# Stick-breaking attention on pairs of neighbouring keys, with the output projection summed over four head pairs

**Profiler page.** One profiled execution on the slowest core, in us unless ns is written; L12 is line 12 of the kernel. 1 busy time (PEld: TensorE's weight loads), 2 busy tenths in 40 slices (PEclk: granted clock), 3 DMA queues, 4 the chain that ended last, 5 costly groups with the idle time before them and its releaser, 6 DMA issues.

```text
span 1657.2 us, 24005 instructions; the slowest of 8 cores (1652.2 to 1657.2 us)
## 1 busy us (share of the span) xinstructions
PE 1218.5 (74%) x6496; PEld 495.5 (30%) x6496; DVE 1060.8 (64%) x2035; ACT 971.1 (59%) x1475; POOL 83.7 (5%) x87
## 2 busy tenths in 40 slices
PE   0325777768778677978978978978988988887663
PEld 0102233323333143333333333332333333332220
DVE  0636567676644667777767776766766766765543
ACT  1122311111111538959969968968968968968892
POOL 1010011121110000000000000000000000000000
PEclk9667788989899689989999997997997998998786
DMA  8974127153040000002002002002002002000224
GB/s 181 257 196 117 51 59 156 55 118 97 1 64 1 1 1 1 1 1 33 1 1 33 1 1 33 2 1 33 1 1 33 1 1 33 1 1 1 51 64 89
DMA packets 24862, 73.43 MB, mean 44 GB/s; under 512 B 2080, under 2 KB 2080, under 8 KB 24736
## 3 DMA queue, kind: packets, MB, share of 16 engines
q1 hardware_dynamic: 17824, 50.92, 11.3%
q0 software_dynamic: 6912, 20.97, 8.4%
HBM read 84.47 MB, written 8.39 MB: 56 GB/s over the span
## 4 chain that ended last, share of the span: by engine, by line
PE 53%; DVE 18%; issue 10%; ACT 10%; DMA 4%; SPq 2%; POOL 1%; DVEq 1%; ACTq 0%; POOLq 0%
PE ps L490 11%; PE ps L450 9%; PE ps L517 7%; PE ps L524 7%; PE ps L538 5%; DMA scratch_sb<-modT 4%; PE ps L550 4%; PE ps L499 4%; DVE xT_sb L859 3%; PE ps L505 3%; ACT scratch_sb L652 3%; ACT scratch_sb L668 2%; PE ps L412 2%; DVE scratch_sb L848 2%; PE ps L393 2%
## 5 line engine op out<-in xcount | busy, mean ns | idle before, releaser
L659 ACT ACTIVATE scratch_sb<-ps 128x1024 bf16<-128x1024 f32 (+2 forms) x320 | 296.0, 925 | 60.4 <-PE ps L550 55.9
L883 DVE TENSOR_TENSOR scratch_sb<-scratch_sb 128x512 bf16<-128x512 bf16 (+1 forms) x512 | 206.8, 415 | 186.7 <-ACT scratch_sb L652 154.8
L668 ACT ACTIVATE scratch_sb<-scratch_sb 128x1024 bf16<-128x1024 bf16 (+2 forms) x320 | 306.7, 959 | 0.0
L652 ACT ACTIVATE scratch_sb<-ps 128x512 bf16<-128x512 f32 (+1 forms) x512 | 279.8, 614 | 36.2 <-PE ps L524 35.4
L517 PE MATMUL ps<-scratch_sb,cst_sb 128*128 128x512 bf16 (+3 forms) x576 | 215.0, 375 | 69.4 <-ACT scratch_sb L652 62.9
L524 PE MATMUL ps<-scratch_sb,cst_sb 128*128 128x512 bf16 (+3 forms) x640 | 235.2, 380 | 2.6 <-ACT scratch_sb L652 1.6
L490 PE MATMUL ps<-xn_sb,wch_sb 128*128 128x512 bf16 x768 | 182.1, 382 | 9.3 <-DVE wch_sb L809 7.5
L859 DVE SCALAR_TENSOR_TENSOR xT_sb<-ps,mod_sb,xT_sb 128x512 f32<-128x512 f32 x256 | 177.6, 735 | 4.3 <-PE ps L505 3.8
L538 PE MATMUL ps<-scratch_sb 128*64 128x512 bf16 (+3 forms) x640 | 138.1, 398 | 52.1 <-DVE scratch_sb L883 46.1
L450 PE MATMUL ps<-xn_sb,wch_sb 128*128 128x512 bf16 x512 | 130.5, 410 | 42.2 <-DVE xn_sb L707 25.8
L716 DVE SCALAR_TENSOR_TENSOR xT_sb<-ps,mod_sb,xT_sb 128x512 f32<-128x512 f32 x128 | 91.1, 747 | 102.5 <-PE ps L413 101.6
(11 more groups left out here) (76 smaller groups left out, 1169.3 us busy)
## 6 DMA issues: line engine op xcount, KB each, us to landing
scratch_sb<-modT SPq DMA_DIRECT2D x64, 512.0 KB, 5.0
xT_sb<-xT SPq DMA_DIRECT2D x4, 2048.0 KB, 32.2
wch_sb<-wB POOLq DMA_DIRECT2D x16, 512.0 KB, 9.4
outT<-xT_sb SPq DMA_DIRECT2D x4, 2048.0 KB, 12.7
wch_sb<-wA POOLq DMA_DIRECT2D x8, 512.0 KB, 16.0
scratch_sb<-wA POOLq DMA_DIRECT2D x8, 512.0 KB, 13.2
wo_sb<-wBo POOLq DMA_DIRECT2D x8, 256.0 KB, 10.5
wo_sb<-wAo POOLq DMA_DIRECT2D x4, 256.0 KB, 20.9
```

Source lines behind the costliest of these rows:

```text
L652: e.activation(out=Pb[:, p2, hh, c0:TT], in_=ps[:, 2 + hh, c0:TT], func=AF.Exp, scale=-1.0).then_inc(s_P, 1)
L659: e.activation(out=Eb[:, u % NE, :, c0:TT], in_=ps[:, 0:2, c0:TT], func=AF.Exp, scale=0.125).then_inc(s_E, 1)
L668: e.activation(out=Lb[:, u % NL, :, c0:TT], in_=Eb[:, u % NE, :, c0:TT], func=AF.Ln, bias=1.0, scale=1.0).then_inc(s_L, 1)
L883: e.tensor_tensor(out=Ab[:, p2, hh, c0:TT], in0=Eb[:, e4, hh, c0:TT], in1=Pb[:, p2, hh, c0:TT], op=ALU.mult).then_inc(s_A, 1)
```

**Old kernel.**

| | before |
|---|---|
| runs, median (lowest to highest) | 1682.11 us (1654.74 to 1732.5), n = 3 |
| the profiled execution, its own time | 1658.77 us |
| its span, slowest core | 1657.2 us |
| PE busy | 1218.5 us (74%) |
| DVE busy | 1060.8 us (64%) |
| ACT busy | 971.1 us (59%) |
| POOL busy | 83.7 us (5%) |
| mean granted TensorE clock, die 0 and die 1 | 0.880 and 0.869 of 2.4 GHz |
| chain that ended last, by engine | PE 53%, DVE 18%, issue 10%, ACT 10% |

**Reference program.**

```python
def stick_breaking_attention(q, k, v):
    ...
        z = jnp.einsum('bhqd,bhkd->bhqk', qb, kb) * inv_sqrt_d
        mask = kpos < qpos
        log_beta = jax.nn.log_sigmoid(z)
        log_1m_beta = jnp.where(mask, log_beta - z, 0.0)
        suffix = lax.cumsum(log_1m_beta, axis=3, reverse=True) - log_1m_beta
        a = jnp.where(mask, jnp.exp(log_beta + suffix), 0.0)
        outs.append(jnp.einsum('bhqk,bhkd->bhqd', a.astype(vb.dtype), vb))
...
    o = o * jax.nn.silu(z)                       # z: the second half of h @ w_qz
    return x + gate[:, None, :] * (o @ w_out)
```

**Modification.** A unit becomes 256 keys: on each partition two neighbouring keys, "par" 0 and 1, whose scores come from keys of stride 2. With X0 and X1 their exponentials, (1 + X0)(1 + X1) = 1 + D, with D = X1 (1 + X0) + X0, so that one logarithm ln(1 + D) stands for both keys. The weight of key 0 is X0 P and that of key 1 is X1 (1 + X0) P, with one P for the pair. VectorE clamps X at 2^31, makes F = 1 + X0, T = X1 F and D = T + X0, and multiplies X0 and T by P in one instruction. A head pair has 20 units. One PSUM bank (BG) holds all background work, three are freed for scores. ScalarE evicts k, q and z and takes the sigmoid of the gate as exp(-ln(1 + exp(-z))); GpSimd clamps it and makes the gate product. The gated head outputs of four head pairs are kept, and the output projection sums the four in PSUM before VectorE adds the result to the residual: 64 such additions and not 256. The plan also places at most 1.9 us of background work (by its own costs) in two places of each step. The core of the diff:

```diff
+EMAX = 2.0 ** 31
+ZMAX = 2.0 ** 60
...
-    return [(jh, qt, kb) for jh in range(8) for qt in range(4) for kb in range(4 * qt + 3, -1, -1)]
+    return [(jh, qt, b) for jh in range(8) for qt in range(4) for b in range(2 * qt + 1, -1, -1)]
...
+            if s + 4 < n:
+                jh, qt, b = units[s + 4]
+                need += [("k", jh, b // 2), ("q", jh, qt)]
+            self.ensure(need, self.pre[s])
+            spent = 0.0
+            for where in (self.mid[s], self.tail[s]):
+                self.advance(where)
+                if s == n + 1:
+                    while self.bg or self.inflight:
+                        self.start(s + 1000, where)
+                        self.advance(where)
+                elif spent == 0.0 or (self.bg and spent + self.bg[0][1].cost <= 1.9):
+                    spent += self.start(s, where)
...
+        if jh % 4 == 3:
+            outs = [Task("out", jh // 4, qt, jo, nsteps=2, cost=0.9) for jo in range(8)]
+            at = 0
+            while at < len(self.bg) and self.bg[at][1].kind == "out":
+                at += 1
+            for k, t in enumerate(outs):
+                self.bg.insert(at + k, [s + 1, t])
+                self.task[("out", t.jh, qt, t.jo)] = t
...
+        zg = cb_([NZG, S], BF16)
+        kT = cb_([2, S], BF16)
+        qT = cb_([2, S], BF16)
+        Vt = cb_([2, 16, 128], BF16)
+        Xb = cb_([NX, 2, 2, TT], BF16)
+        DLb = cb_([NL, 2, TT], BF16)
+        Pb = cb_([2, 2, TT], BF16)
+        woB = cb_([2, D], BF16)
...
+        gate = lambda jh, qt: zg[:, jh % NZG, tl(qt)]
+        BG = ps[:, 7, :]
...
+            e.memset(mask[:], 1.0).then_inc(s_cst, 1)
+            w.wait_ge(s_cst, 4)
+            e.affine_select(out=mask[:], in_=mask[:], pattern=[[-1, 2], [1, 256]], compare_op=ALU.is_gt, fill=0.0, base=0,
+                            channel_multiplier=-2).then_inc(s_cst, 1)
...
+                    elif t.kind == "z" and i == 2:
+                        w.wait_ge(s_ez, t.at["ez"])
+                        e.tensor_scalar(out=ez, in0=ez, scalar1=ZMAX, scalar2=None, op0=ALU.min).then_inc(s_zc, 1)
+                    elif t.kind == "z" and i == 5:
+                        w.wait_ge(s_zb, t.at["zb"])
+                        w.wait_ge(s_zs, t.at["zs"])
+                        if t.jh >= NZG:
+                            w.wait_ge(s_out, 8 * (t.tt + 1))
+                        e.tensor_tensor(out=gate(t.jh, t.tt), in0=zb, in1=ez, op=ALU.mult).then_inc(s_zg, 1)
...
-                            k0 = (4 * t.tt + ii) * 128
+                            k0 = t.tt * TT + (ii // 2) * 256 + ii % 2
...
             # tensor, out
+                        w.wait_ge(s_oz, 4 * (4 * t.jh + 3) + t.tt + 1)
+                        for j in range(4):
+                            m = e.matmul(BG, lhsT=WOB(j)[:, t.jo * 128:(t.jo + 1) * 128], rhs=gate(4 * t.jh + j, t.tt),
+                                         start=(j == 0), stop=(j == 3))
+                        m.then_inc(s_out, 1)
...
+            for s in range(-4, n + 2):
+                u = s
+                if 0 <= u < n and not last(u):
+                    w.wait_ge(s_P, u + 1)
+                    for hh in range(2):
+                        e.matmul(ps[:, 4 + hh, c0_of(u):TT], lhsT=SL, rhs=DLb[:, u % NL, hh, c0_of(u):TT], start=False, stop=True,
                                  skip_group_check=True)
+                u = s + 1
+                if 0 <= u < n:
+                    w.wait_ge(s_L, u + 1)
+                    if u > 0:
+                        w.wait_ge(s_P, u)
+                    for hh in range(2):
+                        i = e.matmul(ps[:, 4 + hh, c0_of(u):TT], lhsT=U, rhs=DLb[:, u % NL, hh, c0_of(u):TT], start=first(u), stop=True,
+                                     skip_group_check=True)
+                    i.then_inc(s_m1, 1)
+                part(plan.pre[s])
+                u = s - 1
+                if 0 <= u < n:
+                    jh, qt, b = units[u]
+                    if first(u) and plan.chain_of[u] > 0:
+                        w.wait_ge(s_oz, plan.chain_of[u])
+                    w.wait_ge(s_A, u + 1)
+                    w.wait_ge(s_vev, 4 * jh + b // 2 + 1)
+                    for par in range(2):
+                        for hh in range(2):
+                            hs = slice(hh * 64, (hh + 1) * 64)
+                            i = e.matmul(ps[hs, 6, c0_of(u):TT], lhsT=Vt[:, jh % 2, 2 * b + par, hs], rhs=Xb[:, u % NX, par, hh, c0_of(u):TT],
+                                         start=first(u) and par == 0, stop=True, skip_group_check=True)
+                    i.then_inc(s_av, 1)
+                u = s + 4
+                for par in range(2):
                     if 0 <= u < n:
+                        jh, qt, b = units[u]
+                        w.wait_ge(s_kq, 8 * jh + 2 * max(b // 2, qt) + 2)
                         if u > 0:
+                            w.wait_ge(s_E, 2 * u - 1 + par)
+                        for hh in range(2):
+                            hs = slice(hh * 64, (hh + 1) * 64)
+                            k0 = b * 256 + par
+                            i = e.matmul(ps[:, 2 * par + hh, c0_of(u):TT], lhsT=kT[hs, jh % 2, k0:k0 + 255:2],
+                                         rhs=qT[hs, jh % 2, qt * TT + c0_of(u):(qt + 1) * TT], start=True, stop=True)
+                        i.then_inc(s_qk, 1)
+                    part(plan.mid[s] if par == 0 else plan.tail[s])
...
             # scalar
+                    if t.kind in ("k", "q") and i == 1:
+                        g, dst = (0, kT) if t.kind == "k" else (2, qT)
+                        w.wait_ge(s_pj, t.at["pj"])
+                        w.wait_ge(s_b3, 3 * t.jh + 1)
+                        if t.jh >= 2:
+                            w.wait_ge(s_qk, 40 * (t.jh - 1))
+                        e.activation(out=dst[:, buf, tl(t.tt)], in_=BG, func=AF.Identity, bias=bias3[:, buf, g:g + 1],
+                                     scale=1.0).then_inc(s_kq, 1)
+                    elif t.kind == "z" and i == 1:
                         w.wait_ge(s_pj, t.at["pj"])
                         w.wait_ge(s_b3, 3 * t.jh + 2)
+                        if t.at["ez"] > 1:
+                            w.wait_ge(s_zg, t.at["ez"] - 1)
+                        e.activation(out=ez, in_=BG, func=AF.Exp, scale=-1.0, bias=nbz[:, buf, :]).then_inc(s_ez, 1)
+                        e.activation(out=zb, in_=BG, func=AF.Identity, bias=bias3[:, buf, 3:4], scale=1.0).then_inc(s_zb, 1)
+                    elif t.kind == "z" and i == 3:
+                        w.wait_ge(s_zc, t.at["zc"])
+                        e.activation(out=ez, in_=ez, func=AF.Ln, bias=1.0, scale=1.0).then_inc(s_zl, 1)
+                    elif t.kind == "z" and i == 4:
+                        w.wait_ge(s_zl, t.at["zl"])
+                        e.activation(out=ez, in_=ez, func=AF.Exp, scale=-1.0).then_inc(s_zs, 1)
...
+            for s in range(-4, n + 2):
                 u = s
                 if 0 <= u < n:
+                    c0 = c0_of(u)
+                    w.wait_ge(s_m1, u + 1)
                     if u >= 2:
+                        w.wait_ge(s_A, u - 1)
+                    e.activation(out=Pb[:, u % 2, :, c0:TT], in_=ps[:, 4:6, c0:TT], func=AF.Exp, scale=-1.0).then_inc(s_P, 1)
+                u = s + 1
                 if 0 <= u < n:
                     c0 = c0_of(u)
+                    w.wait_ge(s_D, u + 1)
+                    e.activation(out=DLb[:, u % NL, :, c0:TT], in_=DLb[:, u % NL, :, c0:TT], func=AF.Ln, bias=1.0, scale=1.0).then_inc(s_L, 1)
+                part(plan.pre[s])
+                u = s + 3
+                for par in range(2):
+                    if 0 <= u < n:
+                        c0 = c0_of(u)
+                        w.wait_ge(s_qk, 2 * u + par + 1)
+                        if u >= NX:
+                            w.wait_ge(s_av, u - NX + 1)
+                        e.activation(out=Xb[:, u % NX, par, :, c0:TT], in_=ps[:, 2 * par:2 * par + 2, c0:TT], func=AF.Exp,
+                                     scale=0.125).then_inc(s_E, 1)
+                    part(plan.mid[s] if par == 0 else plan.tail[s])
...
             # vector
+            for s in range(-4, n + 2):
+                u = s + 2
+                pair = 0 <= u < n
+                if pair:
+                    c0 = c0_of(u)
+                    X, F = Xb[:, u % NX, :, :, c0:TT], DLb[:, u % NL, :, c0:TT]
+                    if u >= NL:
+                        w.wait_ge(s_m1, u - 1)
+                    w.wait_ge(s_E, 2 * u + 2)
+                    e.tensor_scalar(out=X, in0=X, scalar1=EMAX, scalar2=None, op0=ALU.min).then_inc(s_min, 1)
+                part(plan.pre[s])
+                part(plan.mid[s])
+                if pair:
+                    w.wait_ge(s_min, u + 1)
                     if masked(u):
+                        Xd = Xb[:, u % NX, :, :, c0:c0 + 256]
```

(213 more changed lines are left out.)

281 lines of the change are left out of this document (61 added, 220 removed), and 4 rows, old and new, of the table COUNTS.

**Effect.** Run time went up by 6.3%.

| | before | after |
|---|---|---|
| median of the runs | 1669.63 us (1654.74 to 1732.5, n = 4) | 1761.22 us (1757.56 to 1795.05, n = 4) |
| median of the runs that are compared | 1655.95 us (n = 2) | 1758.55 us (n = 3) |
| ratio, after to before | | 1.063, 95% interval 1.058 to 1.068 |
| profiled execution, span | 1657.2 us | 1757.0 us |
| mean granted clock of TensorE, the two dies | 0.880, 0.869 | 0.827, 0.831 |

The kernel became 6% slower.

What follows compares the result with a forecast made beforehand. VectorE was to bound the attention stage at 106 us a head pair, 850 us for eight; with about 35 for waits and tail less overlap, 1,658 - 1,037 + 885 = 1,506, given as 1,510 us (1,440 to 1,590).

Steps and rivals of the forecast that it cites:

- VectorE thus becomes the bound: Attention stage: VectorE at 106 us a head pair, ahead of ScalarE (90) and TensorE; 850 us for eight head pairs.
- the 35 us added for waits and a longer tail less overlap: Attention stage: waits between dependent VectorE instructions and a longer tail, less some overlap, add about 35 us to 850.
- The way named for no gain: Attention: dependent VectorE instructions, single background bank and GpSimd's products stretch the step to 6.5 us; 1,660 us; within 2% 0.05.
- VectorE's work: Attention steps: 0.14 us fixed and 0.55 ns an element, tensor_scalar no faster; a full step of five instructions 4.6 us.
- ScalarE and the output projection: Attention, per head pair: ScalarE's 1,024-element passes at 1.06 us, 90 us in all; VectorE loses three of four output evictions.

**Why the prediction was wrong.**

The change does three things: it makes attention units of two neighbouring keys with one logarithm, sums the output projection over four head pairs, and spreads background work over two places of each step. The prediction was 1,510 us (1,440 to 1,590) against 1,658 before; it measured 1,761, 6.3% slower (interval 5.8 to 6.8%).

**The main cause** is the position of an eviction in the order of an engine. The new plan lets ScalarE (k, q, z) and VectorE (v) evict a projection in the same step in which TensorE begins it. ScalarE then waits for the projection (2.5 us on average for k and q, 156.2 us in 62 waits) while P, whose input is ready, stands behind it; TensorE in turn waits for P and the logarithm. Shown from both sides: with only the evictions moved one step later, and small shifts in the plan that follow from it, the changed kernel took 1505.9 us and not 1758.6, 253 us less; with the evictions of the old kernel moved into the projection's step, it took 1756.1 us, 100 us more than it had.

**The step that failed** was "VectorE thus becomes the bound", and with it the 35 us added for waits and a longer tail less overlap. It took a step to be as long as the busiest engine's work. After the change no engine was busy for more than 69% of the stretch from 850 to 1,050 us; in one turn the work of TensorE (4.6 us) and of ScalarE (2.6 us) stood end to end and took 7.36 us. From 620 us to the end, 1,137 us, VectorE was busy for 693: what I had put at 35 us measured 444. That the plan advances tasks twice a step was in the diff, and I read its two places as room for work, not as an order on three engines.

**The way named for no gain** (a step of 6.5 us from dependent VectorE instructions, the single bank and GpSimd's products) had nearly the right step, 160 steps in 1,087 us being 6.8 us, and the wrong reason. The bank is held longer in the run that takes 1505.9 us. The dependent VectorE instructions and GpSimd's two products for each gate tile are unchanged in it, too.

**VectorE's work** was overestimated. I gave tensor_scalar the rate of tensor_tensor, from an instruction of 256 elements and 279 ns. The clamp of 2,048 bf16 elements took 0.735 us on average and F (1,024) 0.43, not 1.27 and 0.70; a full step was 3.76 us, not 4.6. From these two an element costs a tensor_scalar about 0.30 ns (an estimate), half of what I gave, with 0.13 us fixed; at 256 elements the fixed part is a large share, so that row could not tell the rates apart. In the Trainium skill, "VectorE: DVE Perf Modes", section "The perf-mode tier table", tensor_scalar on bf16 in SBUF runs at four elements a cycle (693 ns for 2,048) and tensor_tensor at two (1,224 ns). The trace agrees: the product of 2,048 took 1,222 ns, and the median clamp 687.

**ScalarE and the output projection** went as forecast in kind. A pass over 1,024 elements kept its price (1.02 us after, 1.06 before), ScalarE's busy time fell from 971 to 806 us, and 192 of 256 output evictions of 0.73 us went away. None of it could shorten a loop in which every engine waited for another.

**The clock** made the loss larger, but did not start it. It was granted at 0.83 from 900 to 1,500 us, against 0.91 before. With only the evictions moved it was 0.91 again, so the lower clock came with the loop. The two levels, 1.2 and 2.4 GHz, show in single turns: TensorE had been idle for 2.3 us before the two matmuls of SL and for 0.3 behind them when the pair of U matmuls at 1014.10 us took 1.01 us, at a granted 0.50; the pair at 1021.46, behind 1.5 and 0.4 us of idle time, took 0.59 us at 1.00. Which idle time brings the lower level is not shown here. The 5,856 matmuls were busy for 1,166 us in the changed kernel and for 1,066 with the evictions late, so they were 99 us longer in sum, by the clock or by standing alone. How much of the 253 us is the clock's was not separated. The old kernel with early evictions lost its 100 us at 0.89.

**The number I gave** is what the kernel takes once the loop is open (1505.9), and that is luck: two errors met there. I had 850 us of VectorE work and 35 for everything else; in that run VectorE was busy for 703 of the 884 us from 620 us on, and the other 181 are waits and the tail. VectorE is then the busiest engine, as forecast, with 82% of the stretch from 650 to 1,450 us, close before TensorE (79) and ScalarE (78).

**What stays open**: the tail behind the last score pass grew from 41 to 67 us (65 with the late evictions). The last output projections, four times as heavy and through one bank, are the likely reason; no run took that apart. Nor was the output projection put back alone, nor the old kernel's one place per step.

**What to carry to other kernels.**

An eviction of background work must not stand ahead of an instruction on the critical loop while its matmuls are still running: place it a full step behind them. Before forecasting that a balanced pipeline will run at its busiest engine's pace, write down one step's order on every engine, and follow one turn from each wait to the instruction that ends it; the sum of that turn is a floor beside the busiest engine's. When all engines are less busy after a change and the time is longer, look for an idle gap that ends on a producer of background work, and for what stands behind it.

**What the runs showed of the hardware.**

Tensor_scalar on bf16 in SBUF cost 0.27 to 0.31 ns an element (0.735 us for 2,048, 0.432 for 1,024, 0.295 for 512), half of tensor_tensor's 0.52; by these rows 0.13 to 0.16 us of an instruction is fixed (an estimate). The short fold of 256 elements with a per-partition scalar took 0.28 us before and 0.32 after, about half of it fixed by that estimate, so it says little of the rate. GpSimd's clamp of 512 f32 elements averaged 1.52 us in the kernel after and 1.86 in the faster one, where VectorE is busy for 82% of the time, and VectorE's T went from 685 ns (900 to 1,500 us) to 707 (800 to 1,300 us). That goes with what the Trainium skill says in "GPSIMD Engine Reference", section "Specifications", that its SBUF interfaces are shared with VectorE, but no run isolated it.

TensorE's granted clock can change within a few us: it was 0.50 from 1,014.0 to 1,016.6 us in the kernel after and 1.00 from 1,021.4 to 1,027.1.
